# Windowed attention scores in two float32r passes from high and low parts, with the mixer's loads in another order

### What is the reference?

```python
def windowed_sink_attention(q, k, v, sink):          # q, k: RMS-normed per head before
    ...
    scores = jnp.einsum('bnqkgd,bnskd->bnkgqs', qb, kb).astype(jnp.float32) * (Dh ** -0.5)
    ...
    scores = jnp.where(valid[None, :, None, None], scores + bias[None, None], -jnp.inf)
    m = jnp.maximum(jnp.max(scores, axis=-1, keepdims=True), sink_l)
    p = jnp.exp(scores - m)
    denom = jnp.sum(p, axis=-1, keepdims=True) + jnp.exp(sink_l - m)
    out = jnp.einsum('bnkgqs,bnskd->bnqkgd', (p / denom).astype(v.dtype), vb)
    return out.reshape(B, S, H * Dh)
...
def parallel_head_group_mixer(h, w_in, q_g, k_g, sink, conv_w, conv_b, gate_b, out_g, w_out):
    ...
    aq, ak, av, mq, mk, mv, mo, gates = jnp.split(h @ w_in, splits, axis=-1)
    aq = rmsnorm(aq.reshape(B, S, ATT_HEADS, ATT_HEAD_DIM), q_g)
    ak = rmsnorm(ak.reshape(B, S, ATT_KV_HEADS, ATT_HEAD_DIM), k_g)
    ...
    att_out = windowed_sink_attention(aq, ak, av, sink)
    ...
    h_fwd = mlstm_chunkwise(mq, mk, mv, i_f, jax.nn.log_sigmoid(f_f))
    h_bwd = rev(mlstm_chunkwise(rev(mq), rev(mk), rev(mv), rev(i_b), rev(jax.nn.log_sigmoid(f_b))))
    ml = rmsnorm(h_fwd + h_bwd, out_g.reshape(ML_HEADS, ML_HEAD_DIM)).reshape(B, S, ML_WIDTH)
    ml_out = jax.nn.sigmoid(mo) * ml
    return jnp.concatenate([att_out, ml_out], axis=-1) @ w_out
...
def reference(x, mem, ...):
    x = x + parallel_head_group_mixer(rmsnorm(x, norm_mix_g[l]), ...)
    x = x + memory_cross_attention(rmsnorm(x, norm_mem_g[l]), rmsnorm(mem, mem_kv_norm_g[l]), ...)
    x = x + expert_choice_ffn(rmsnorm(x, norm_ffn_g[l]), ...)
```

### What was edited?

The projection now writes each normed query and key as two arrays: the value rounded to float32r (`aqH`, `akH`) and the rest (`aqL`, `akL`). That adds a copy and a subtraction on VectorE for each of its 20 units of 512 columns, and a second store. The mixer loads the high parts of the queries on partitions 0 to 63 and the low parts on 64 to 127, the high parts of the keys on both halves, and the low parts of the keys on 0 to 63; GpSimd copies them from single staging buffers into pairs of float32r tiles. A score is then one pass over 128 partitions (high and low queries with high keys) and one over 64 (high queries with low keys), in place of one float32 matmul. The product of the two low parts isn't computed. Queries and keys of a tile are loaded ahead of its mLSTM inputs, and the values alone wait for the last reader of their buffer. The state chunks are loaded ahead of the two first tiles' inputs, which come in between from the sixth chunk on. The memory's key and value weights are loaded in two halves, the second one in the phase that uses it.

```diff
@@ -213,9 +214,10 @@
                 for j in range(GROUP):
                     sp.dma_start(staged(i, j), x_v[i * GROUP + j]).then_inc(x_in[i % 2][j], 16)
 
-            def send_flat(dst, n, col):
-                sp.wait_ge(m["flat_ready"], n + 1)
-                sp.dma_start(dst[:, col:col + GT], flat[n % 2][:, 0:GT]).then_inc(flat_out[n % 2], 16)
+            def send_parts(high, low, n, col):
+                sp.wait_ge(m["flat_ready"], NFT + n + 1)
+                sp.dma_start(high[:, col:col + GT], root[n % 2][:]).then_inc(high_out[n % 2], 16)
+                sp.dma_start(low[:, col:col + GT], flat[n % 2][:, 0:GT]).then_inc(flat_out[n % 2], 16)
 
             def send_conv(f, n, i):
...
@@ -261,7 +263,8 @@
                     v = u - Q0
                     for c in range(2 if u < K0 else 1):
                         for i in range(GROUPS):
-                            send_flat(s["aqT"][2 * v + c] if u < K0 else s["akT"], NFT + (2 * v + c) * GROUPS + i, i * GT)
+                            high, low = (s["aqH"][2 * v + c], s["aqL"][2 * v + c]) if u < K0 else (s["akH"], s["akL"])
+                            send_parts(high, low, (2 * v + c) * GROUPS + i, i * GT)
                 if u == K0:
                     with sp.Fori(0, TILES // 2) as t:
...
@@ -462,6 +466,8 @@
                             act.wait_ge(m["flat_ready"], NFT + n - 1)
                         act.activation(raw[b][:], pq[b][:], ACT.Copy).then_inc(m["q_taken"], 1)
                         act.wait_ge(m["ssq_done"], n + 1)
+                        if n >= 2:
+                            act.wait_ge(high_out[b], n // 2 * 16)
                         act.activation(root[b][:], pss[b][:], ACT.Sqrt, bias=k["eps"][:], scale=1.0 / ATT_DIM).then_inc(m["root_ready"], 1)
                 if v == K0 or v >= W0:
...
@@ -551,7 +557,11 @@
                         dve.wait_ge(m["inv_ready"], n + 1)
                         dve.wait_ge(flat_out[b], (NFT + n) // 2 * 16 + 16)
                         dve.scalar_tensor_tensor(out=flat[b][:, 0:GT], in0=raw[b][:], scalar=(gq if v < K0 else gk)[:, 0:1],
-                                                 in1=root[b][:], op0=ALU.mult, op1=ALU.mult).then_inc(m["flat_ready"], 1)
+                                                 in1=root[b][:], op0=ALU.mult, op1=ALU.mult).then_inc(m["normed"], 1)
+                        dve.wait_ge(m["normed"], n + 1)
+                        dve.tensor_copy(root[b][:].bitcast(F32R), flat[b][:, 0:GT]).then_inc(m["qk_high"], 1)
+                        dve.wait_ge(m["qk_high"], n + 1)
+                        dve.tensor_tensor(flat[b][:, 0:GT], flat[b][:, 0:GT], root[b][:], ALU.subtract).then_inc(m["flat_ready"], 1)
 
 
...
@@ -724,12 +734,12 @@
         bias = p.sb("bias", [P, AH, W])
         dist = p.sb("dist", [P, W])
         sink, nsink = p.sb("sink", [P, AH]), p.sb("nsink", [P, AH])
-        q, v = pair("q", [P, ATT_W // P, P]), pair("v", [P, BK, KV_W])
-        kk = pair("k", [P, 2, ATT_KV, W])
+        q_raw, kh_raw, kl_raw = p.sb("q_raw", [P, AH, P]), p.sb("kh_raw", [P, ATT_KV, W]), p.sb("kl_raw", [ATT_DIM, ATT_KV, W])
+        q, v = pair("q", [P, AH, P], F32R), pair("v", [P, BK, KV_W])
+        kh, kl = pair("kh", [P, ATT_KV, W], F32R), pair("kl", [ATT_DIM, ATT_KV, W], F32R)
         sc, pr, prT = pair("sc", [P, W]), pair("pr", [P, W]), pair("prT", [P, W])
...
@@ -741,6 +751,7 @@
             k1 = [lent.sb(f"k{b}", [P, MH, P]) for b in range(DEEP)]
             v1 = [lent.sb(f"v{b}", [P, MH, HD]) for b in range(DEEP)]
         th, gg, junk = (p.sb(n, [P, ML_W]) for n in ("th", "gg", "junk"))
+        ob = pair("ob", [P, ATT_W])
         parts = room[:].rearrange("p r (c n) -> p (r c) n", n=ML_W)
         hb, hs = parts[:, 6], parts[:, 7]
...
@@ -772,8 +783,8 @@
             p.sem(n) for n in ("hb_ready", "hs_ready", "squared", "rstd_step", "gate_th", "gate_mid", "gate_ready", "final_ready"))
         block = p.block()
 
-        aq_v = s["aqT"].rearrange("c p t -> p c t")
-        ak_v = s["akT"].rearrange("(g d) t -> d g t", g=ATT_KV)
+        aqh_v, aql_v = (s[n].rearrange("c (e d) t -> d (c e) t", e=2) for n in ("aqH", "aqL"))
+        akh_v, akl_v = (s[n].rearrange("(g d) t -> d g t", g=ATT_KV) for n in ("akH", "akL"))
         qk_v = s["qkT"].rearrange("f p t -> p f t")
         FWD, BWD = 0, 1
...
@@ -815,32 +826,46 @@
                     "p (h e) -> p h e", h=MH)).then_inc(ml_in[b], 16)
                 sp.dma_start(mo[b][:], s["wide"][n, :, W_O:W_O + ML_W]).then_inc(ml_in[b], 16)
 
-            def load_att(n):
+            def load_queries(n):
+                b = n % 2
+                lo, hi = edges(n)
+                keys = slice((n - 1 + lo) * P, (n - 1 + hi) * P)
+                if n >= 1:
+                    sp.wait_ge(q_taken, n)
+                sp.dma_start(q_raw[0:ATT_DIM], aqh_v[:, :, n * P:(n + 1) * P]).then_inc(q_in, 16)
+                sp.dma_start(q_raw[ATT_DIM:P], aql_v[:, :, n * P:(n + 1) * P]).then_inc(q_in, 16)
+                for half in range(2):
+                    sp.dma_start(kh_raw[ATT_DIM * half:ATT_DIM * (half + 1), :, lo * P:hi * P], akh_v[:, :, keys]).then_inc(q_in, 16)
+                sp.dma_start(kl_raw[:, :, lo * P:hi * P], akl_v[:, :, keys]).then_inc(q_in, 16)
+
+            def load_values(n):
                 b = n % 2
                 lo, hi = edges(n)
                 sp.wait_ge(headed, AH * n + AH)
-                sp.dma_start(q[b][:], aq_v[:, :, n * P:(n + 1) * P]).then_inc(q_in[b], 16)
-                for half in range(2):
-                    sp.dma_start(kk[b][64 * half:64 * half + 64, half, :, lo * P:hi * P],
-                                 ak_v[:, :, (n - 1 + lo) * P:(n - 1 + hi) * P]).then_inc(q_in[b], 16)
-                sp.dma_start(v[b][:, lo:hi, :], s["wide"].rearrange("t p n -> p t n")[:, n - 1 + lo:n - 1 + hi, 0:KV_W]).then_inc(q_in[b], 16)
+                sp.dma_start(v[b][:, lo:hi, :], s["wide"].rearrange("t p n -> p t n")[:, n - 1 + lo:n - 1 + hi, 0:KV_W]).then_inc(v_in[b], 16)
 
             sp.wait_ge(ones_set, DEEP + 2)
             for n, c in order1[0:DEEP]:
                 load_state(n, c)
+            load_queries(0)
             sp.dma_start(sink[:], a["att_sink"][0].partition_broadcast(P)).then_inc(sink_in, 16)
             sp.dma_start(gain[:], a["ml_out_norm_g"][0].partition_broadcast(P)).then_inc(gain_in, 16)
-            sp.wait_ge(zeroed, 2)
-            for n in range(2):
-                load_ml(n)
-                load_att(n)
             for n, c in order1[DEEP:]:
                 load_state(n, c)
+                if n == DEEP + 2:
+                    load_ml(0)
+                if n == DEEP + 5:
+                    load_queries(1)
+                    load_values(0)
+                    load_values(1)
+                if n == DEEP + 8:
+                    load_ml(1)
             p.load_early(sp, early)
             for n in range(2, TILES + 2):
                 if n < TILES:
+                    load_queries(n)
                     load_ml(n)
-                    load_att(n)
+                    load_values(n)
                 sp.wait_ge(scaled, n)
                 sp.dma_start(s["mix"][n - 1, :, 0:ATT_W], ob[n % 2][:]).then_inc(out_sent[n % 2], 16)
                 sp.wait_ge(final_ready, n - 1)
@@ -856,8 +881,18 @@
                 pool.memset(v1[b][:, :, ML_DIM:], 1.0).then_inc(ones_set, 1)
             for b in range(2):
                 pool.memset(va[b][:, :, ML_DIM:], 1.0).then_inc(ones_set, 1)
-            for b in range(2):
-                pool.memset(kk[b][:], 0.0).then_inc(zeroed, 1)
+
+            def take_queries(n):
+                b = n % 2
+                lo, hi = edges(n)
+                at = slice(lo * P, hi * P)
+                pool.wait_ge(q_in, 80 * (n + 1))
+                if n >= 2:
+                    pool.wait_ge(scored, AH * (n - 1))
+                pool.tensor_copy(q[b][:], q_raw[:])
+                pool.tensor_copy(kh[b][:, :, at], kh_raw[:, :, at])
+                pool.tensor_copy(kl[b][:, :, at], kl_raw[:, :, at]).then_inc(q_taken, 1)
+
             pool.iota(dist[:], pattern=[[-1, W]], base=P, channel_multiplier=1,
                       allow_small_or_imprecise_dtypes=True).then_inc(dist_made, 1)
             for h in range(AH):
...
@@ -872,6 +907,7 @@
             pool.wait_ge(gain_in, 16)
             pool.tensor_scalar(gain[:], gain[:], 0.5, None, ALU.mult).then_inc(gain_ready, 1)
             pool.wait_ge(gain_ready, 2)
+            take_queries(0)
             pool.wait_ge(upd1_done, LAST)
 
...
@@ -890,6 +926,8 @@
                 scale_q(0, d)
                 mask(0, d)
             for n in range(TILES):
+                if n + 1 < TILES:
+                    take_queries(n + 1)
                 pool.wait_ge(gate_th, n + 1)
                 if n >= 1:
...
@@ -972,10 +1010,13 @@
             def score(n, h):
                 b, (lo, hi) = n % 2, edges(n)
                 if h == 0:
```

(42 more changed lines are left out.)

### Where does the old version spend its time?

The page is one execution under the profiler, slowest core; times in us unless marked ns, Lnnn a source line. Parts: engine busy times, 40 slices in busy tenths (PEclk is TensorE's granted clock), DMA queues, the critical chain, the costliest instruction groups (busy, mean ns, idle before and its releaser), DMA issues. The chain is left out here.

```text
span 2869.0 us, 46365 instructions
## 1 busy us (share of the span) xinstructions
PE 2608.2 (91%) x17205; PEld 2321.5 (81%) x17205; DVE 1430.1 (50%) x2635; ACT 1096.7 (38%) x2050; POOL 331.4 (12%) x414
## 2 busy tenths in 40 slices
PE   7999999928999769989699839999999999999997
PEld 6887799927787648877588729999999999999996
DVE  6536600036666632236555565555555555656553
ACT  6433211115655521123333214444444444444442
POOL 2000000012433300010022210000000000010100
PEclk9999999959999979999899859999999999999998
DMA  5212111157667432210012236666666666666662
GB/s 169 85 63 71 58 53 61 46 138 213 166 167 174 122 121 88 88 45 1 9 78 84 102 102 196 208 207 207 207 207 207 204 210 207 207 206 206 206 208 72
DMA packets 295171, 392.09 MB, mean 137 GB/s; under 512 B 24144, under 2 KB 236112, under 8 KB 294992
## 3 DMA queue, kind: packets, MB, share of 16 engines
q1 hardware_dynamic: 285776, 355.96, 39.1%
q0 software_dynamic: 9216, 33.56, 4.7%
HBM read 324.19 MB, written 65.27 MB: 136 GB/s over the span
## 5 line engine op out<-in xcount | busy, mean ns | idle before, releaser
L2238 PE MATMUL moe_pg<-moe_xh,moe_guh 128*128 128x256 f32 x2048 | 582.6, 284 | 6.9 <-DVE moe_xl L2326 6.9
L2238 PE MATMUL moe_pg<-moe_xh,moe_gul 128*128 128x256 f32 x2048 | 580.2, 283 | 0.0
L2238 PE MATMUL moe_pg<-moe_xl,moe_guh 128*128 128x256 f32 x2048 | 580.2, 283 | 0.0
L2238 PEld LDWEIGHTS moe_pg<-moe_xh,moe_guh 128*128 128x128 f32 x2048 | 393.4, 192 | 16.7 <-issue 12.3
L2238 PEld LDWEIGHTS moe_pg<-moe_xl,moe_guh 128*128 128x128 f32 x2048 | 393.5, 192 | 3.2
L2238 PEld LDWEIGHTS moe_pg<-moe_xh,moe_gul 128*128 128x128 f32 x2048 | 393.4, 192 | 0.0
L2315 DVE TENSOR_TENSOR moe_gul<-lists_gu,moe_guh 128x2048 fp32r<-128x2048 f32 x128 | 293.5, 2293 | 178.3 <-ACT moe_guh L2263 178.3
L2263 ACT ACTIVATE moe_guh<-lists_gu 128x2048 fp32r<-128x2048 f32 x128 | 243.2, 1900 | 57.8 <-PEq L2196 57.7
L2285 ACT ACTIVATE moe_gs<-moe_pg 128x256 f32<-128x256 f32 x128 | 49.1, 383 | 465.6 <-PE moe_pg L2238 465.6
L2225 PE MATMUL moe_py<-moe_wdh,moe_hh 128*128 128x512 f32 x512 | 205.9, 402 | 0.0
L2225 PE MATMUL moe_py<-moe_wdl,moe_hh 128*128 128x512 f32 x512 | 200.0, 391 | 0.0
(11 more groups left out here) (391 smaller groups left out, 5387.6 us busy)
## 6 DMA issues: line engine op xcount, KB each, us to landing
lists_gu<-in_w_exp_gate SPq DMA_DIRECT2D x64, 1024.0 KB, 5.2
lists_gu<-in_w_exp_up SPq DMA_DIRECT2D x64, 1024.0 KB, 7.8
lists_wd<-in_w_exp_down SPq DMA_DIRECT2D x64, 1024.0 KB, 4.8
proj_w<-in_w_in SPq DMA_DIRECT2D x11, 1024.0 KB, 6.2
scratch_wide<-proj_wide SPq DMA_DIRECT2D x64, 128.0 KB, 1.7
mix_qk<-scratch_qkT SPq DMA_DIRECT2D x16, 512.0 KB, 3.8
mix_nm<-scratch_negM SPq DMA_DIRECT2D x32, 256.0 KB, 6.1
mix_ei<-scratch_eiT SPq DMA_DIRECT2D x32, 256.0 KB, 6.5
```

Of the source, the lines that this page charges most:

```text
L2238: mm = pe.matmul(pg[f % 2][:, q, :], w[f % RING][:, q, c, :], x[b][:, c, :], start=(c == 0 and n == 0), stop=(c == KD - 1 and n == 2))
```

### How long did it take before?

| what | value |
|---|---|
| runs of the kernel | 2872.63 us median of 3 (2863.32 to 2873.27) |
| the profiled execution | 2870.65 us, span 2869.0 us, mean granted clock 0.956 |
| PE busy | 2608.2 us (91%) |
| PEld busy | 2321.5 us (81%) |
| DVE, ACT, POOL busy | 1430.1, 1096.7, 331.4 us |
| DMA | 392.09 MB, mean 137 GB/s |
| mixer, states | about 605 to 668 us of the span |
| mixer, tiles | about 668 to 990 us of the span |

### What happened to the run time?

Slower: a run takes 1.1% more time than it did.

The kernel with the change took 2901.48 us (median of 4 runs, 2899.15 to 2903.78) against 2872.95 us before: ratio 1.0114, 95% interval 1.01 to 1.0128. It is 29 us slower. The prediction had 2835 us.

The account below looks back on a forecast made before the run. The prediction took TensorE to bound the mixer's block loop (19.1 of 20 us busy). Its terms, 42 - 12 + 3 + 5 = 38 us saved from 2869.0 us, gave 2835 us, range 2815 to 2860.

Parts of the forecast that it names:

- 33 in the tiles: Mixer's block loop of 16 tiles: 42 us saved on scores, 12 us given back, 3 us won on the values' wait.
- hide behind its matmuls: Projection: the two added VectorE operations were to be covered by the matmuls there, so no time was counted for them.
- where I had counted 42 us: Mixer scores: two float32r passes replace one float32 product, saving 0.34 us on 112 full scores, 0.23 on 16 narrower.
- 121 ns for 256 columns: Rate of the expert matmuls, from which 384 columns were estimated at 182 ns, two score passes at 0.36 us.
- where I had counted 5 won: State chunks: loading them ahead of the tile inputs ends TensorE's idling behind two blocks of loads, saving 5 us.
- the reason I had priced at 3 us: Mixer tiles: queries and keys travel ahead, so 3 us of the 14.7 us wait for the values is won.
- The 12 us that I took off for a tighter loop: Mixer's block loop: exp and maxima take a larger share of the shorter loop, giving back 12 us.
- The way to slower that I named: Mixer loads: 0.45 MB more per block at 161 GB/s makes a tile 23 us, 48 us more, 2920 us in all.

### Why was the prediction wrong?

The forecast was 38 us less in all: 33 in the tiles, 5 in the state chunks, nothing in the projection. By the profiles the tiles gained 14 us, the state chunks lost 16 and the projection lost 31.

**The main cause: a pause of 2.2 us in the projection, paid with 61 us at half clock.** I had written that the added VectorE operations "hide behind its matmuls". They do, in busy time: TensorE has no wait for them in the trace. But they make the last keys ready later, and each group of keys now has two stores. Both delay the first store of the wide part (values and gates, 144 columns a product), which stands behind them on the same sequencer and has to free one of two buffers before ScalarE and then TensorE can go on. In the kernel before, that chain had about 1 us of slack left. TensorE stood still for 2.22 us, its granted clock then fell from 2.4 to 1.2 GHz, and it stayed there through the rest of the 144-column products, to 422.9 us of the span. With two wide stores issued ahead of the last key stores, and nothing else altered, the kernel took 2870.6 us instead of 2901.5, with the clock at 1.00 through that stretch. The old kernel with the change's projection alone took 2895.3 us against 2867.2, with the same pause. So the pause, with the clock that follows it, is worth 28 to 31 us, as much as the whole slowdown; the other parts (16 us lost in the state chunks, 14 won in the tiles) nearly cancel. The failed step is that the projection was put at nothing: a term of 31 us was missing from the sum.

**The scores saved nothing, where I had counted 42 us.** I took 121 ns for 256 columns from a long run of expert products, all over 128 partitions, and scaled it by columns to 0.36 us for the two passes. Measured: 0.71 us from the first pass to the next transposes, against 0.70 us for the float32 product of the kernel before. With one float32 product put back under the new loads the tiles took 312.5 us, against 310.5. The 312.5 hold 10.3 us of waits for VectorE that the two passes don't have, and the 310.5 hold 5 us lost at half clock in the first tile; with both taken out the float32 product is some 3 us the cheaper one (my estimate). So the two passes saved nothing. The lost part is in the weight loads. The second pass uses 64 partitions; its load starts with the pass and not under the product before it, and the same happens to the transposes behind it. With zeros on the other 64 partitions and both passes over 128 the load goes under the first pass, a score takes 0.44 us, and the kernel took 15 us less (ratio to before 1.0061 in place of 1.0114). Scaling a price by columns was the second failed step: the rate was that of another row shape and another neighbourhood, and 42 us of saving stood in the sum where there was none. The Trainium skill, TensorE: Matmul & The Clock Gate, "The mechanism" in Part 3, says in one sentence that a weight load overlaps products in flight only when its row group differs, and in another that it is pulled ahead when its row group doesn't conflict or it goes to the background weight buffer. The first doesn't hold in these traces: the load of 128 rows started 0.08 us into a pass of 128 rows, and the load of 64 rows was the one that waited, 0.34 us; the measurement decides. Why the hardware orders them so, and which buffer a load takes, is not shown here.

**The order of the loads in the state stage cost 11 us, where I had counted 5 won.** I reasoned by bytes and DMA share: the engines were full, so the order would matter little. The ring holds three chunks, and a load waits for the chunk that frees its buffer; behind up to 2 MB of tile inputs the ring runs dry, and while TensorE works it off little is asked of the DMA engines, whose share fell to 0.18 to 0.41 in those stretches. How long TensorE takes for that decides the loss. After each of four long waits it worked at the lower clock, so that the same products took 32.4 us against 27.2, and once it waited 3.4 us for VectorE. The stage took 76.7 us against 60.7. With the tile inputs back ahead of the last twelve chunks it took 66.0, with 27.2 us of products and no such wait, and the kernel 7 us less. The remaining gap was 4 us longer than before, as 0.9 MB more at some 240 GB/s would make it (my estimate).

**The tiles did become faster, for the reason I had priced at 3 us.** They took 310.5 us against 324.1 in one profile of the old mixer and 316.7 in another. The wait for the values, 14.7 us before, is gone, and with it the falls of the clock behind the longest waits: of 15 tile periods of the kernel before (from one tile's last scaling to the next), three were 22.7 to 23.9 us and the others 20.9 or less, while after all but the last two were 19.44. That this comes from the loads and not from the scores is shown by the kernel with the float32 score and the new loads: 312.5 us, although it waits 10.3 us for VectorE. The 12 us that I took off for a tighter loop showed only when a saving was there: with full-row passes the tiles took 291.6 us, and TensorE waited 6.6 us for the exponential and 5.3 us for VectorE in them.

**The way to slower that I named was the wrong one.** I had feared that the loads hold their 161 GB/s, which would have stretched a tile to 23 us. They didn't hold it: from 760 to 920 us of the span the mixer moved 202 to 208 GB/s at a share of 0.74 to 0.79, and a tile took 19.4 us. With the three causes mended together (the first wide stores ahead of the last key stores, the tile inputs ahead of the last twelve chunks, both passes over 128 partitions) the kernel took 2842.6 us, 25 us faster than before. So the saving was there, and these three points had hidden it.

### What carries over to other kernels?

Where a stage is handed over to the next one through a shared sequencer and two buffers, count the slack of that chain before more work or another store is put ahead of it; here a pause of 2 us was followed by 61 us at half clock, 30 us of time. Price a matmul from rows of the same rows, columns and neighbours, down to the start of the next instruction, and look whether its weight load begins under the product before. When other loads are put between the refills of a small ring, bytes alone don't give the cost: ask how long the ring lasts, and how fast it is worked off after the wait.

### What did the runs show of the hardware?

- After a pause of 2.22 us the granted clock fell to 0.5 and stayed for 61 us, with TensorE at work all the time on 144-column products; it was back 1.8 us after the first product of 256 columns. All five kernels with the pause show it, the old one with the change's projection among them: 61 to 65 us at half clock, and 1.8 to 5.1 us from the first 256-column product to the full clock. Without the pause the same 144-column products ran at 1.00. The kernels with the pause began their state chunks at 639 to 642 us, the three without it at 607 to 609.
- A float32r pass of 384 columns over 64 partitions, behind one over 128, was followed by the next instruction after 0.37 us, the same pass over 128 partitions after 0.18 us. The pass ahead of it was followed by it after 0.35 and 0.26 us.
- A VectorE sum of 128x8 took 0.99 us while GpSimd copied 128x1024, and 156 ns otherwise. In all 13 tiles where they met so, it ended within 0.03 us of the copy's end. The Trainium skill, GPSIMD Engine Reference, "Specifications", says that GpSimd's SBUF interface is shared with VectorE and that instructions with two SBUF inputs contend; this sum has two, and the trace agrees. The reciprocal right behind it, with one input, took 0.20 us under the next copy.
